# The head of a four-layer decoder trunk: later issue of three input pieces, squares on one engine, matmuls of zeros, and another order of half-tile matmuls

**Profiler page.** How to read it: one execution, slowest core, us unless ns; L and a number is a source line. 1 busy time by engine, 2 the same in 40 slices (tenths; PEclk the granted TensorE clock), 3 DMA queues, 4 the chain that set the end, 5 groups by cost and what they waited for, 6 DMA issues and landing times.

```text
span 2064.5 us, 27873 instructions; the slowest of 8 cores (2061.6 to 2064.5 us)
## 1 busy us (share of the span) xinstructions
PE 2027.4 (98%) x9790; PEld 958.0 (46%) x9978; DVE 1048.6 (51%) x1512; ACT 655.0 (32%) x1394; POOL 84.7 (4%) x164
## 2 busy tenths in 40 slices
PE   6999999999999999999999999999999999999998
PEld 4444444444444444444444444444444444444446
DVE  4276505664555545545504663266545556466545
ACT  4632172113332224232163114511142322332322
POOL 0000000000000000000000000000000000000000
PEclk9999999999999999999999999999999999999999
DMA  7743443444443443344344344343443444355352
GB/s 164 168 80 64 80 82 63 81 89 75 82 77 69 80 82 71 73 82 82 68 76 82 62 82 72 72 82 62 82 80 68 78 82 76 68 123 123 71 93 83
DMA packets 40489, 171.84 MB, mean 83 GB/s; under 512 B 3104, under 2 KB 19616, under 8 KB 23712
## 3 DMA queue, kind: packets, MB, share of 16 engines
q0 software_dynamic: 23040, 151.01, 40.3%
q1 hardware_dynamic: 17312, 19.03, 2.9%
HBM read 312.63 MB, written 8.39 MB: 155 GB/s over the span
## 4 chain that ended last, share of the span: by engine, by line
PE 97%; DMA 1%; issue 1%; DVE 0%; ACT 0%; DVEq 0%; SPq 0%; ACTq 0%
PE bank L574 43%; PE bank L533 21%; PE bank L350 21%; PE bank L433 11%; PE bank L538 1%; DMA x_sb<-x 1%; PE bank L286 0%; PE bank L318 0%; PE bank L326 0%; DVE x_sb L352 0%; DVE x_sb L341 0%; ACT sq L259 0%; DVEq L149 0%; PE bank L393 0%; ACT L277 0%
## 5 line engine op out<-in xcount | busy, mean ns | idle before, releaser
L574 PE MATMUL bank<-hT,wslot 128*128 128x512 bf16 x4014 | 881.0, 379 | 4.5
L574 PEld LDWEIGHTS bank<-hT,wslot 128*128 128x128 bf16 x4096 | 400.2, 98 | 484.2 <-issue 2.9
L533 PE MATMUL bank<-hT,wslot 128*128 128x512 bf16 x1996 | 456.3, 379 | 2.8
L350 PE MATMUL bank<-y_sb,wslot 128*128 128x512 bf16 (+1 forms) x2043 | 428.9, 369 | 1.9
L350 PEld LDWEIGHTS bank<-y_sb,wslot 128*128 128x128 bf16 x2080 | 202.9, 98 | 224.4 <-issue 0.2
L533 PEld LDWEIGHTS bank<-hT,wslot 128*128 128x128 bf16 x2048 | 195.2, 98 | 212.6 <-issue 0.3
L583 DVE TENSOR_TENSOR wx<-bank,tm 128x512 f32<-128x512 f32 x128 | 88.5, 691 | 241.5 <-PE bank L574 230.0
L541 ACT ACTIVATE tsz<-bank 128x512 f32<-128x512 f32 x128 | 76.6, 599 | 362.0 <-PE bank L533 361.9
L259 ACT ACTIVATE sq<-x_sb 128x512 f32<-128x512 f32 (+1 forms) x126 | 77.7, 617 | 305.0 <-DVE x_sb L352 305.0
L581 ACT ACTIVATE tm<-bank 128x512 f32<-128x512 f32 x128 | 76.3, 596 | 296.3 <-PE bank L574 290.8
L433 PE MATMUL bank<-wslot,hT 128*128 128x512 bf16 x756 | 166.7, 379 | 0.6
(11 more groups left out here) (57 smaller groups left out, 1068.8 us busy)
## 6 DMA issues: line engine op xcount, KB each, us to landing
wslot<-wt POOLq DMA_DIRECT2D x127, 1024.0 KB, 8.9
wslot<-wt POOLq DMA_DIRECT2D x32, 512.0 KB, 8.3
x_sb<-x SPq DMA_DIRECT2D x8, 1024.0 KB, 19.3
out<-x_sb SPq DMA_DIRECT2D x9, 512.0 KB, 4.1
out<-x_sb SPq DMA_DIRECT2D x14, 256.0 KB, 2.4
wsb_sb<-wsb SPq DMA_DIRECT2D x2, 1024.0 KB, 8.9
v_sb<-wt POOLq DMA_DIRECT2D x1, 1024.0 KB, 14.8
cst_sb<-cst SPq DMA_DIRECT2D x1, 148.0 KB, 8.8
```

Source lines behind the costliest of these rows:

```text
L350: P.add("pe", lambda e, k=k: e.matmul(banks[b][:, 0:n], lhsT=W[:, dd, k, :], rhs=y_sb[:, k, t0:t0 + n], start=(k == 0), stop=(k == KI - 1) ...
L533: P.add("pe", lambda e, bk=bk, W=W, jj=jj, m=m, k=k, t0=t0: e.matmul(banks[bk][:, :], lhsT=W[:, jj, m, k, :], rhs=hT[:, k, t0:t0 + TB], st ...
L574: P.add("pe", lambda e, bk=bk, W=W, m=m, k=k, t0=t0: e.matmul(banks[bk][:, :], lhsT=W[:, m, k, :], rhs=hT[:, k, t0:t0 + TB], start=(k == 0 ...
```

**Timings so far.**

| | before |
|---|---|
| time, median of 3 runs | 2065.91 us |
| profiled execution: its own time | 2066.09 us |
| profiled execution: span of the slowest core | 2064.5 us (cores: 2061.6 to 2064.5) |
| PE busy | 2027.4 us, 98% of the span |
| DVE, ACT, POOL busy | 1048.6, 655.0, 84.7 us |
| chain that ended last | PE 97%, DMA 1% (x_sb<-x), issue 1% |
| mean granted TensorE clock | 0.997 to 0.998 on all cores |

**Task.**

```python
def rmsnorm(x, g):
    y = xf * lax.rsqrt(jnp.mean(xf * xf, axis=-1, keepdims=True) + EPS)
    return y * g
def mixer_a(h, w_in, v_norm_g, w_s, b_s, w_out):
    u, v, z = jnp.split(h @ w_in, 3, axis=-1)
    v = rmsnorm(v, v_norm_g)
    ...
for i in range(DEPTH):                       # 4 layers, x is (8, 2048, 1024) float32
    h = rmsnorm(x, norm_g[i])
    x = x + (mixer_a if i % 2 == 0 else mixer_b)(h, ...)
return rmsnorm(x, final_g)
```

**Change tried.**

- x pieces two to four are issued once piece one has landed; the second half of the first weight tile waits for its first half instead of for piece one.
- Both halves of the squares of each piece are made on ACT.
- TensorE multiplies a tile of zeros (`junk[0]`) into bank 5, 28 times ahead of the first matmuls and 6 times behind `sq_sum` of the first piece. Nobody reads the results.
- `left` and `right` are used for pieces one and two alone; pieces three and four use `group` with all 512 columns, and the eviction of the four groups of those pieces lies behind each pair.

```diff
         def sq_piece(q):
             t0 = q * PC
-            P.add("act", ... out=sqv(q)[:, 0:4, :], in_=x_sb[:, 0:4, t0:t0 + PC], func=AF.Square) ...
-            P.add("dve", ... out=sqv(q)[:, 4:8, :], in0=x_sb[:, 4:8, t0:t0 + PC], in1=x_sb[:, 4:8, t0:t0 + PC], op=ALU.mult) ...
+            for h in range(2):
+                P.add("act", ... out=sqv(q)[:, 4 * h:4 * h + 4, :], in_=x_sb[:, 4 * h:4 * h + 4, t0:t0 + PC], func=AF.Square) ...
+
+        def keep_warm(n):
+            for _ in range(n):
+                P.add("pe", lambda e: e.matmul(banks[5][:, :], lhsT=ones_bf[:, :], rhs=junk[0], start=True, stop=True),
+                      reads=(("onesb",), ("ta", 0)), writes=(("bank", 5),))
...
-            for q in range(3):
+            keep_warm(28)
+            for q in range(2):
                 raw_h(q)
                 sq_piece(q)
                 left(2 * q)
                 left(2 * q + 1)
                 if q:
                     turn_rstd(q - 1)
                 sq_sum(q)
+                if not q:
+                    keep_warm(6)
+            raw_h(2)
+            sq_piece(2)
             right(0)
             right(1)
-            turn_rstd(2)
-            raw_h(3)
-            sq_piece(3)
+            turn_rstd(1)
             right(2)
             right(3)
-            sq_sum(3)
-            right(4)
-            right(5)
-            group(6)
-            turn_rstd(3)
-            v_evict(0, 6, 0, True)
-            group(7)
-            v_evict(0, 7, 1, True)
+            raw_h(3)
+            for q in range(2, 4):
+                group(2 * q)
+                sq_sum(q)
+                if q == 2:
+                    sq_piece(3)
+                group(2 * q + 1)
+                turn_rstd(q)
+                v_evict(0, 2 * q, (2 * q) % 6, True)
+                v_evict(0, 2 * q + 1, (2 * q + 1) % 6, True)
...
+        P.add("dve", lambda e: e.memset(junk[0], 0.0), writes=(("ta", 0),))
...
         input_x(0)
         ...
         for q in range(1, 4):
-            input_x(q)
-        head = [load_wtile(0, split=True, after=((), xk(0, 0, PC)))]
+            input_x(q, after=xk(0, 0, PC))
+        head = [load_wtile(0, split=True, after=((), (("w", 0, 0),)))]
```

More of the change, by code:

```diff
@@ L309, in sq_piece @@
             t0 = q * PC
[L310 to L313, removed]
+            for h in range(2):
+                P.add("act", lambda e, h=h: e.activation(out=sqv(q)[:, 4 * h:4 * h + 4, :], in_=x_sb[:, 4 * h:4 * h + 4, t0:t0 + PC], func=AF.Square),
+                      reads=tuple(r for k in range(4 * h, 4 * h + 4) for r in xk(k, t0, PC)), writes=sq_keys(q, h))
+        def keep_warm(n):
+            for _ in range(n):
+                P.add("pe", lambda e: e.matmul(banks[5][:, :], lhsT=ones_bf[:, :], rhs=junk[0], start=True, stop=True),
+                      reads=(("onesb",), ("ta", 0)), writes=(("bank", 5),))
         def sq_sum(q):
```

**Estimate beforehand.** The prediction took ACT to bound the head: 14.6 us of work from piece three's landing at 21 us, last turn near 35.6 us against 43.25, 7.6 us saved, taken as 7; hence 2059.0 us, range 2055.5 to 2063.0.

**Effect.** Change in run time: -0.22%.

| | before | after |
|---|---|---|
| time, median (15 runs each, same chips) | 2066.26 us | 2061.68 us |
| ratio, 95% interval | | 0.9978 (0.9969 to 0.9987) |
| profiled execution: time, span of the slowest core | 2066.09, 2064.5 us | 2060.32, 2058.8 us |
| median span of dies 0 and 1 | 2062.0, 2062.3 us | 2058.0, 2058.4 us |

The change takes 4.6 us off, by 0.1 to 0.3%. Core 6 is the slowest in both profiles, and there it is 5.7 us; the profiled execution of after is also at the lower end of its runs. Some executions of either kernel run longer, with one or both dies at a lower granted clock; the medians count all executions, the ratios and the mean spans leave those out.

A forecast was written before the change was run, and what follows sets the result against it.

The forecast's parts named there:

- the limit that it added up, ACT's work: In the head, with PE at full clock, ACT becomes the limit; PE's last turn comes near 35.6 us.
- Its total: Gain at the head's end: 43.25 less 35.6 is 7.6 us, taken as 7 for gaps.
- the half clock of the ten us behind 20 us: In the head, PE runs at granted clock 0.50 for ten us; the full clock would save some 5 us.
- the later issue lets piece one and the first weight half go first: On the head's full DMA engines (share 0.99), later issue removes no bytes but puts piece one and the weight half first.
- pieces three and four would land about as before: In the head, the later DMA issue leaves the landing of x pieces three and four about unchanged.
- 14.6 us of ACT's work: ACT from piece three's landing to PE's last turn: squares 4.2, evictions 7.5, factors 2.0, turns 0.9 us.
- that landing at 21 us: Piece three of x in the head, landed by 22.77 us at most before, was estimated to land at 21 us.
- the sum of 7.6 us: Head's end of 43.25 us before, less PE's last turn near 35.6 us by ACT's chain.
- The way to a slower kernel: Late issue empties the DMA engines, piece three lands near 27 us, PE idles to half clock; about 2069 us; slower chance 0.01.

**Why the prediction was right, and where it was not.**

The prediction, 2059 us with 2055.5 to 2063, held the measured 2061.7 us, in part by luck: it did not name the early landing of piece two, which brought the gain, and the limit that it added up, ACT's work, is not the one that holds, but ends at the same time. Its total was larger than the gain: 7 us against 4.6.

**The main cause.** The second half of the first weight tile now waits for the first half. Both weight halves and the x pieces run on the same DMA engines, which are full (0.94 or more of the slowest core's time from 8 to 24 us, before and after), so the half that is not needed yet no longer takes their time from piece two: DVE's product of that piece with its gains, its first use, begins at 15.3 to 16.8 us instead of 18.9 to 19.7. The price is that the half itself lands at 23.4 us on the slowest core instead of near 18.0. The matmuls of piece two now run inside the wait for the second weight half and piece three, and the order with the right halves of pieces one and two ahead of piece three lets PE go on from the landing of the weight half without a long wait; with the wait goes the fall of the clock behind it. Both parts are needed. The kernel before with these two alone took 2061.8 us; with the DMA issues of before the changed kernel took 2065.0 us, with the order of before 2066.8 us. In numbers of the slowest core: PE starts its last long run at 23.5 us and needs 14.3 us to the next tile, where it started at 20.4 us and needed 23.

**The clock: right that it fell, wrong in size for most cores and in the cure.** The prediction gave some 5 us to the half clock of the ten us behind 20 us. As an estimate that is right for the core whose rows it read (16 matmuls in 3.85 us where 1.91 are possible), but that core had the longest fall of the eight: on six others the granted clock of the stretches from 20 to 26 us was 0.61 to 0.82, which makes about 3.4 us at half clock, and on the last about 6.8 us. Half of that time, averaged over the eight cores, gives an estimate of 2.3 us for the clock, out of 4.3 us by which the mean span fell. On the slowest core, which sets the time, the same estimate gives 5.1 of 5.7 us. The other 2 us of the mean are then the filled wait, and a run agrees: where zeros in the kernel before kept the clock up behind 20 us, on six cores, the spans were 2060.2 to 2060.9 us, and the changed kernel's mean is 2058.5 us.

The zeros are not the cure. With them alone the kernel before took 2065.0 us: its mean span fell by 1.6 us, from 2062.8 to 2061.2, but two cores still had the long fall. In the changed kernel the clock stays up behind 20 us also without them on seven of eight cores, and it took 2061.3 us, the same. What differs from before is the waits of PE there, 1.3 us at most where each core had waited 2.2 to 2.8 us; that these decide is argued from the traces. The zeros end at 10.2 to 11.4 us, and PE then idles 1.4 to 2.7 us: on five of the eight cores the clock was down behind that, and the first 16 matmuls took 2.4 to 3.6 us, against 1.9 us on the three others and 3.3 to 3.6 us on all eight without zeros. Neither shows in the time, because PE waits later anyway.

**What goes first on the DMA engines: wrong.** The prediction said that the later issue lets piece one and the first weight half go first. Over the eight cores piece one's squares began at 7.5 to 9.3 us instead of 8.0 to 9.4, and PE's first matmuls at 12.0 to 13.4 instead of 12.6 to 14.2, half a microsecond that ends in a later wait. That pieces three and four would land about as before was right. What came clearly earlier was piece two, by the other DMA edit: with all pieces issued at once and only the weight half held back, its gains began at 15.1 to 16.6 us.

The Trainium skill, "DMA: Bandwidth & Descriptors", section "Queues, rings and completion order", says that a DMA engine goes round between the queues that have work, packet by packet. The trace agrees as far as it shows: from 8 to 17 us on the slowest core the weights' queue took 60.7% and that of x 38.3% of the engines' time before, and 35.5% and 64.2% after.

**The bound by ACT: the length right, the landing mis-sized, the limit not ACT's alone.** The prediction counted 14.6 us of ACT's work from the landing of piece three to the last turn; measured were 14.4 us, from 23.36 us, when its squares begin, to 37.76 us. But it put that landing at 21 us. Piece three lands at 22.9 us on the slowest core, no earlier than before, and ACT still has the factor of piece two to finish then. These 2.4 us, less the 0.2 us by which the stretch was shorter, are what the sum of 7.6 us had too much: the head ends some 5.5 us earlier there, and the span is 5.7 us shorter. That ACT is the limit is not what the runs show: PE needs 14.3 us behind the second weight half, which lands at 23.4 us, and the two chains end together. In the kernel before with the DMA edits and the new order alone, where DVE still makes half the squares, PE waits for ACT at no turn, and the time was 2061.8 us, no better.

The rest of the way, from 5.7 to 4.6 us, lies between executions. The kernel before has a core near 2064.5 us in each of them (2064.6 on average). The slowest core of the changed kernel took 2058.8 us in the profiled execution, but 2060.0 us on average. No trace shows where those cores lose the 1.2 us. Without zeros one core of the trace had the clock fall behind the wait for the second weight half, and its next 16 matmuls took 3.28 instead of 1.91 us; it may be the same.

**The way to a slower kernel did not come.** In the prediction's way to about 2069 us the late issue leaves the DMA engines empty, and piece three lands near 27 us. The engines' share on the slowest core is 0.94 or more in the stretches from 8 to 24 us, and piece three lands at 22.9 us.

**What to carry to other kernels.**

While DMA engines are full, issuing a transfer early is not free: it takes time from those needed sooner. Look for the transfer that is needed last and let it wait for the one needed first, and order the matmuls so that what has landed runs ahead of what has not; here each of the two brought little or nothing without the other. Relieving one engine brings nothing where another chain ends as late: here ACT's work and PE's, behind two different transfers, ended together. Before zeros are added to hold the clock, see whether the idle stretch can be filled with real work, and read the depth and length of a slow spell on all cores, not on the slowest alone.

**What the runs showed of the hardware.**

- Without zeros ahead of them, the first 16 matmuls of a core run slowly though its rows show a granted clock of 1.00: they took 3.23 us on the slowest core before, and 3.57 us on core 0 of the changed kernel without zeros. On one core of the kernel before with zeros, where the zeros ended 1.0 us ahead of them, the same 16 took 1.91 us. So 1.00 in a stretch ahead of the first recorded change of clock need not mean full speed; the length of the matmuls tells more.
- Nearly the same idle does not always bring the clock down. In the changed kernel without zeros, PE waited 1.50 us on core 2 and 1.59 us on core 6 for the second weight half; behind it core 6 was at 0.50 from 23 to 26 us, core 2 at 1.00 (rows below). In the changed kernel with the order of before and waits of 1.9 to 2.8 us for piece three, it was down behind them on six cores of eight; two cores with 2.1 us stayed at 1.00. What a wait costs in clock differs from core to core in one execution, and the time is that of the slowest core.
- The Trainium skill, "TensorE: Matmul & The Clock Gate", section "Why this matters for your kernels", advises against idle gaps between bursts of matmuls. The runs agree that such gaps cost clock, and show it behind shorter ones than it warns of: 2.50 us ahead of a fall to 0.50 with the order of before, and 1.59 us above. They add that zeros ahead of a wait that stays do not help: behind one of 3.60 us the clock fell all the same.

The two waits of the second point, on core 2 and then on core 6:

```profile
22.61 1.91 PE L437 MATMUL bank<-wslot,y_sb 128*128 128x256 bf16 x16 [1.50 <-DMA wslot<-wt]
...
22.43 3.28 PE L437 MATMUL bank<-wslot,y_sb 128*128 128x256 bf16 x16 [1.59 <-DMA wslot<-wt]
```
